# Leading projection tiles of a two-layer backbone: other column pieces, other order of the pieces and of a few small steps

### What does this kernel compute?

```python
def conv_ffn(u, w_up, conv_w, conv_b, w_down, grid):
    h = u @ w_up                                  # (640 x 1024) @ (1024 x 5632)
    h = dwconv3(h, conv_w, conv_b)                # width 3, inside each row of 64 latent tokens
    g, up = jnp.split(h, 2, axis=-1)
    return (jax.nn.gelu(g, approximate=True) * up) @ w_down

def trunk(x, cond, ...):
    for i in range(DEPTH):
        sh1, sc1, g1, sh2, sc2, g2 = modulation(cond, ada_w[i], ada_b[i])
        u = rmsnorm(x, norm_gain[i, 0]) * (1 + sc1) + sh1
        y = mlstm_mixer(u, ...) if i == 0 else retention_mixer(u, ...)
        x = x + g1 * rmsnorm(y, norm_gain[i, 1])
        u = rmsnorm(x, norm_gain[i, 2]) * (1 + sc2) + sh2
        x = x + g2 * rmsnorm(conv_ffn(u, ...), norm_gain[i, 3])
```

### Which lines change?

The four leading tiles take their columns in other pieces. Tiles 0 and 1 go in 256, 256 and 128 columns, tiles 2 and 3 in 256 and 384; before, each went in 256, 64 and 320. The second piece of tile 0 waits for chunks 2 and 3 alone. As the column split in PSUM is now at 256 and not at 320, the readers of these tiles in layer 1 cut there too. With it come a later place of the turns of chunks 0 and 1 in `last_runs`, the step s of chunk 4 ahead of the step u of chunk 3, an earlier turn of the modulation in the out projection of layer 1 (behind run 0 and not run 2 of unit 3), another order of GpSimd's row transfers, and a DMA scratch of 4096 and not 2048. Five small tiles become views of one, and `x_sum` shares the memory of `tok_rstd`.

```diff
-        TURN_BEHIND = {2: 0, 3: 1, 4: 2}
+        TURN_BEHIND = {(0, 3): 0, (0, 4): 1, (1, 4): 2}
         END_STEPS = (...
-                     ("s", 2), ("u", 1), ("x", 3), ("y", 4), ("s", 3), ("u", 2), ("x", 4), ("u", 3), ("s", 4), ("u", 4))
+                     ("s", 2), ("u", 1), ("x", 3), ("y", 4), ("s", 3), ("u", 2), ("x", 4), ("s", 4), ("u", 3), ("u", 4))
...
                     write_rows(2, 1, pre_a[:, 1, :, :])
+                    pool.wait_ge(row_out, 128)
+                    read_pre(2)
                     write_rows(3, 0, post_a[:, 1, :, :])
                     pool.wait_ge(row_out, 160)
-                    read_pre(2)
...
+                            for b, (lo, hi) in enumerate(((0, LEAD), (LEAD, TOK))):
+                                ins = a.activation(qk[:, t, lo:hi], src[:, b, 0:hi - lo], ACT.Copy,
+                                                   scale=1.0 if t < 2 else DK ** -0.5)
+                            ins.then_inc(done, 1)
...
+                        if layer == 1 and (led or early):
+                            for half, (lo, hi) in enumerate(((0, LEAD), (LEAD, TOK))):
+                                ins = a.activation(conv[:, b, lo:hi], src[:, half, 0:hi - lo], ACT.Identity, scale=scale, bias=bias)
...
-                def products(m, spans):
+                def products(m, b, ks=range(KT)):
 
                     w_of = (highs[m // 2], lows[m // 2])
-                    for k in range(KT):
+                    lo, hi = ((0, LEAD), (LEAD, 2 * LEAD if m < 2 else TOK), (2 * LEAD, TOK))[b]
+                    bank, off = ((0, 0), (1, 0), (1, LEAD))[b]
+                    for k in ks:
+                        if b > 0 and m == 0 and k % 4 == 0:
+                            pe.wait_ge(ul_tok, 10 * (gap - 1) + 5 + 2 * b + k // 4)
                         at = ats[m % 2] + k * step
                         for n, (w, x) in enumerate(((w_of[0], u_high), (w_of[0], u_low), (w_of[1], u_high))):
-                            for b, lo, hi in spans:
-                                ins = pe.matmul(outs[m][:, b, lo - b * HALF:hi - b * HALF], w[:, at:at + P], x[:, k, lo:hi],
-                                                start=(k == 0 and n == 0), stop=(k == KT - 1 and n == 2))
+                            ins = pe.matmul(outs[m][:, bank, off:off + hi - lo], w[:, at:at + P], x[:, k, lo:hi],
+                                            start=(k == 0 and n == 0), stop=(k == KT - 1 and n == 2))
...
                 for m in range(2):
-                    products(m, ((0, 0, LEAD),))
+                    products(m, 0)
                 turn_scaled(gap, 3)
                 pe.wait_ge(l_split[1], splits[1].add())
-                products(2, ((0, 0, LEAD),))
+                products(2, 0)
+                products(3, 0)
+                products(0, 1)
                 turn_scaled(gap, 4)
-                products(3, ((0, 0, LEAD),))
-                pe.wait_ge(ul_tok, 10 * (gap - 1) + 10)
-                for m in range(4):
-                    products(m, ((0, LEAD, HALF), (1, HALF, TOK))).then_inc(made[m // 2], 1)
+                products(1, 1)
+                for m in range(2):
+                    products(m, 2).then_inc(made[0], 1)
+                for m in range(2, 4):
+                    products(m, 1).then_inc(made[1], 1)
...
-                        if u == 3 and c == 2:
+                        if u == 3 and c == 0:
                             ada_turn(P_TURN)
...
-    nc = bacc.Bacc("TRN2", target_bir_lowering=False, num_devices=1, dynamic_dma_scratch_size=2048)
+    nc = bacc.Bacc("TRN2", target_bir_lowering=False, num_devices=1, dynamic_dma_scratch_size=4096)
```

More of the change, by code:

```diff
@@ L108, in hybrid_step @@
         wait_here = sb("wait_here", [P, 1])
[L109 to L113, removed]
+        end_mem = sb("end_mem", [P, 5, CH])
+        end_sums, end_base, end_rstd, x_rstd = end_mem[:, 0:2, :], end_mem[:, 2, :], end_mem[:, 3, :], end_mem[:, 4, :]
+        x_sum = tok_rstd
         row_mem = sb("row_mem", [P, 3, D_MODEL])
@@ L1098, in evac_qkv @@
                         out = qk[:, t, :].rearrange("p (b t) -> p b t", b=2)
-                        if led and t >= 2:
-                            a.wait_ge(made[1], outs[1].add())
-                            a.activation(out, lead_more[t - 2], ACT.Copy, scale=DK ** -0.5).then_inc(led_out, 1)
+                        if led:
+                            if t >= 2:
+                                a.wait_ge(made[1], outs[1].add())
+                                src, done = AT[:, 2 * t - 4:2 * t - 2, :], led_out
+                            else:
+                                s = pj(0)
+                                src, done = PJ[:, s, :, :], pj_free[s]
+                            for b, (lo, hi) in enumerate(((0, LEAD), (LEAD, TOK))):
+                                ins = a.activation(qk[:, t, lo:hi], src[:, b, 0:hi - lo], ACT.Copy,
+                                                   scale=1.0 if t < 2 else DK ** -0.5)
+                            ins.then_inc(done, 1)
                         else:
@@ L1289, in convolve @@
                     def convolve(b, src):
-                        a.activation(conv[:, b, :].rearrange("p (b t) -> p b t", b=2), src,
-                                     ACT.Identity, scale=cols[:, ds(t + (COL_CONV + (layer * 3 + 1) * 2 * FT + b * FT), 1)],
-                                     bias=cols[:, ds(t + (COL_CONVB + layer * 2 * FT + b * FT), 1)]).then_inc(conv_begun, 1)
+                        scale = cols[:, ds(t + (COL_CONV + (layer * 3 + 1) * 2 * FT + b * FT), 1)]
+                        bias = cols[:, ds(t + (COL_CONVB + layer * 2 * FT + b * FT), 1)]
+                        if layer == 1 and (led or early):
+                            for half, (lo, hi) in enumerate(((0, LEAD), (LEAD, TOK))):
+                                ins = a.activation(conv[:, b, lo:hi], src[:, half, 0:hi - lo], ACT.Identity, scale=scale, bias=bias)
+                        else:
+                            ins = a.activation(conv[:, b, :].rearrange("p (b t) -> p b t", b=2), src[:, :, 0:HALF],
+                                               ACT.Identity, scale=scale, bias=bias)
+                        ins.then_inc(conv_begun, 1)
                     def gelu():
@@ L1306, in up_pair @@
                                 multiplied_before()
-                            convolve(b, lead_more[b])
+                            convolve(b, AT[:, 2 * b:2 * b + 2, :])
                         gelu()
@@ L1311, in up_pair @@
                         s = pj(s_in)
-                        convolve(0, PJ[:, s, :, 0:HALF])
+                        convolve(0, PJ[:, s, :, :])
                         if early:
@@ L1320, in up_pair @@
                         multiplied_before()
-                        convolve(1, PJ[:, second, :, 0:HALF])
+                        convolve(1, PJ[:, second, :, :])
                         if early:
@@ L1940, in _, with taps @@
                         end_step(2, kind, c, OUT_BANKS[1])
-                def taps(t, b, led=False):
+                def taps(t, b, led=False, early=False):
                     if led:
-                        src, done = lead_more[b], lead_taps
+                        src, done = AT[:, 2 * b:2 * b + 2, :], lead_taps
                     else:
@@ L1948, in taps @@
                         pjn.add()
-                        src, done = PJ[:, s, :, 0:HALF], pj_free[s]
+                        src, done = PJ[:, s, :, :], pj_free[s]
+                    cut = LEAD if layer == 1 and (led or early) else HALF
                     v.wait_ge(conv_begun, cvn.add())
-                    pieces = ((0, 0, 1, PROMPT), (0, PROMPT, (HALF - PROMPT) // GRID_W, GRID_W),
-                              (1, 0, HALF // GRID_W, GRID_W))
+                    pieces = ((0, 0, 1, PROMPT), (0, PROMPT, (cut - PROMPT) // GRID_W, GRID_W),
+                              (1, 0, (TOK - cut) // GRID_W, GRID_W))
                     for tap in (0, 2):
@@ L1957, in taps @@
                             z = src[:, bank, lo:lo + n * w].rearrange("p (r w) -> p r w", w=w)
-                            o = conv[:, b, bank * HALF + lo:bank * HALF + lo + n * w].rearrange("p (r w) -> p r w", w=w)
+                            o = conv[:, b, bank * cut + lo:bank * cut + lo + n * w].rearrange("p (r w) -> p r w", w=w)
                             o, z = (o[:, :, 1:w], z[:, :, 0:w - 1]) if tap == 0 else (o[:, :, 0:w - 1], z[:, :, 1:w])
@@ L1966, in up_pair @@
                 def up_pair(t, tile, slot, led=False, early=False, wide=UNIT):
-                    taps(t, 0, led)
+                    taps(t, 0, led, early)
                     if early:
                         low_weights(slot)
-                    v.wait_ge(*taps(t, 1, led))
+                    v.wait_ge(*taps(t, 1, led, early))
                     v.wait_ge(gelu_ready, gen.add())
@@ L2232, in last_runs @@
                         ins.then_inc(run_done, 1)
```

(4 more changed lines are left out.)

### Where does the old version spend its time?

How to read it: one execution, slowest core, us unless ns; L and a number is a source line. 1 busy time by engine, 2 the same in 40 slices (tenths; PEclk the granted TensorE clock), 3 DMA queues, 4 the chain that set the end, 5 groups by cost and what they waited for, 6 DMA issues and landing times.

```text
span 1963.7 us, 27999 instructions
## 1 busy us (share of the span) xinstructions
PE 1897.6 (97%) x11493; PEld 1710.0 (87%) x11493; DVE 918.6 (47%) x1697; ACT 631.9 (32%) x875; POOL 142.5 (7%) x160
## 2 busy tenths in 40 slices
PE   6999999989999999998999999999979999999998
PEld 5768987769998999878999999997768998899987
DVE  4415446476542556354543343435235563356533
ACT  4323234353332333243322222233134332133312
POOL 3100001400000000021000000010000000000002
PEclk8999999999999999999999999999989999999999
DMA  9843103753422222222232321426421222322221
GB/s 272 336 172 98 54 28 125 250 183 67 126 75 75 70 81 68 83 84 95 70 102 70 103 64 46 123 78 245 163 65 35 74 69 70 97 65 79 71 86 54
DMA packets 189063, 204.65 MB, mean 104 GB/s; under 512 B 7803, under 2 KB 161139, under 8 KB 183987
## 3 DMA queue, kind: packets, MB, share of 16 engines
q1 hardware_dynamic: 177331, 179.55, 29.4%
q0 software_dynamic: 4144, 13.17, 2.0%
q10 hardware_dynamic: 7504, 10.74, 1.6%
HBM read 188.19 MB, written 11.06 MB: 101 GB/s over the span
## 4 chain that ended last, share of the span: by engine, by line
PE 84%; DVE 7%; issue 4%; DMA 2%; POOL 2%; ACT 2%; DVEq 0%; POOLq 0%
PE PJ L2179 40%; PE AT L2209 9%; PE PJ L2407 9%; PE PJ L2209 7%; PE PJ L2378 2%; PE AT L2249 2%; PE AT L2158 1%; PE AT L2605 1%; PE PJ L2190 1%; PE PJ L2249 1%; PE AT L2621 1%; DVE h_both L1515 1%; PE AT L2618 1%; DVE uT L1498 1%; PE AT L2443 1%
## 5 line engine op out<-in xcount | busy, mean ns | idle before, releaser
L2179 PE MATMUL PJ<-h_both,w_high 128*128 128x320 f32 x3584 | 674.6, 310 | 0.0
L2179 PEld LDWEIGHTS PJ<-h_both,w_high 128*128 128x128 f32 x3584 | 562.4, 188 | 3.0 <-issue 1.7
L1960 DVE SCALAR_TENSOR_TENSOR sq<-PJ,cols,sq 128x127 f32<-128x127 f32 (+2 forms) x504 | 189.0, 430 | 245.2 <-ACT sq L1290 234.2
L2179 PE MATMUL PJ<-h_both,w_low 128*128 128x320 f32 x1280 | 291.6, 309 | 0.0
L1546 DVE TENSOR_TENSOR w_low<-ring,w_high 128x2048 fp32r<-128x2048 f32 (+1 forms) x66 | 147.3, 2232 | 168.4 <-ACT w_high L953 168.4
L2179 PEld LDWEIGHTS PJ<-h_both,w_low 128*128 128x128 f32 x1280 | 214.1, 188 | 0.0
L953 ACT ACTIVATE w_high<-ring 128x2048 fp32r<-128x2048 f32 (+1 forms) x66 | 122.6, 1857 | 174.6 <-PE PJ L2209 111.0
L2407 PE MATMUL PJ<-w_high,h_both 128*128 128x256 f32 (+1 forms) x672 | 161.2, 331 | 0.0
L1560 DVE TENSOR_TENSOR ring_low<-ring,w_high 128x2048 fp32r<-128x2048 f32 x36 | 82.3, 2286 | 140.5 <-ACT w_high L971 139.5
L1290 ACT ACTIVATE sq<-PJ,cols 128x640 f32<-128x640 f32 x84 | 74.4, 886 | 202.0 <-PE PJ L2179 194.2
L2407 PEld LDWEIGHTS PJ<-w_high,h_both 128*128 128x128 f32 x672 | 115.3, 191 | 16.5 <-issue 5.2
(11 more groups left out here) (344 smaller groups left out, 2755.5 us busy)
## 6 DMA issues: line engine op xcount, KB each, us to landing
ring<-in_ffn_w_up SPq DMA_DIRECT2D x88, 512.0 KB, 5.1
ring<-in_ret_w_in SPq DMA_DIRECT2D x24, 1024.0 KB, 7.7
hT<-in_ada_w SPq DMA_DIRECT2D x22, 1024.0 KB, 5.9
ring<-in_ffn_w_down SPq DMA_DIRECT2D x40, 512.0 KB, 4.3
ring<-in_ml_w_in SPq DMA_DIRECT2D x12, 1024.0 KB, 9.6
turn<-in_ada_w SPq DMA_DIRECT2D x10, 1024.0 KB, 6.6
ring<-in_ret_w_out SPq DMA_DIRECT2D x6, 1024.0 KB, 5.0
turn<-in_ada_w SPq DMA_DIRECT2D x8, 512.0 KB, 8.1
```

The lines of the kernel that those rows point to most:

```text
L1960: ins = v.scalar_tensor_tensor(o, z, scalar, o, ALU.mult, ALU.add)
L2179: ins = pe.matmul(PJ[:, s, b, 0:HALF], w[:, at + k * step:at + k * step + P], x[:, k, b * HALF:(b + 1) * HALF], start=(k == 0 and n == 0), ...
```

### How long did it take before?

| | |
|---|---|
| median of 3 runs | 1964.45 us (1964.24 to 1967.51) |
| profiled execution | 1965.46 us, span 1963.7 us |
| TensorE (PE) busy | 1897.6 us, 97% |
| VectorE (DVE) busy | 918.6 us, 47% |
| ScalarE (ACT) busy | 631.9 us, 32% |
| chain that ended last | PE 84%, DVE 7%, issue 4% |
| longest wait of PE | line L2224 on DVE line L1507: 18.5 us in 3 times, the longest 10.2 us |
| `lead_tokens` products (L2249), gap 1 | first starts 892.4, last starts 936.7 us |
| the same, gap 2 | first starts 1480.5, last starts 1526.1 us |

### What was expected?

TensorE was taken to bound the kernel, running dry in both gaps. Fewer passes 2 x 5.6, filled waits 2 x 6 and the row read 11 summed to 34 us saved: 1930 us, between 1922 and 1942.

### What happened to the run time?

New time over old: 0.9833, so faster.

| | before | after |
|---|---|---|
| median | 1964.35 us (1962.63 to 1967.51) | 1931.63 us (1930.81 to 1933.56) |
| ratio | | 0.9833, 95% interval 0.9816 to 0.985 |
| profiled span | 1963.7 us | 1929.0 us |
| TensorE busy, matmuls | 1897.6 us, 11493 | 1879.3 us, 11397 |
| TensorE's waits for VectorE's step s, ahead of a turn | 18.5 us in 3 times | none listed |

The account below looks back on a forecast made before the run.

Parts of the forecast that it names:

- The row wait: Gap 2: factor-row read ahead of two unneeded writes, modulation turned earlier; gap 2 moves up about 11 us.
- Fewer matmuls: Leading tiles of both gaps: fewer passes by new column pieces, 5.6 us a gap.
- The wait for chunk 4 filled: Both gaps: tile 3 and tile 0's second piece fill TensorE's wait for chunk 4, 6 us in each gap.
- the slow clock: Gap 1, behind the chunk 4 wait: 8 transposes took 1.97 us; counted as avoided within the 6 us a gap.
- Reading the tiles out of PSUM in two parts and the later turns hide: Doubled evacuations and a later turn of chunk 0 hide; at most 1 us comes back.
- The strongest rival: Both gaps: TensorE waits for weight split and two-part evacuations, row read stays late; near 1970 us, slower 0.02.

### Why the prediction held, and where steps of it missed

The kernel became 32.7 us faster (1964.35 to 1931.63 us), where 34 us were forecast, from three causes of like size. Two lie at the leading tiles of the two gaps: fewer matmuls, 10.6 us, and TensorE's wait for chunk 4 filled with other pieces, 11.6 us. The third is that VectorE no longer waits in gap 2 for the DRAM read of factor rows, 11.1 us: from the squaring of chunk 0's last bank to its step x it took 12.74 us before and 1.61 us after. With the row order, the place of the modulation and the DMA scratch put back the kernel took 1941.6 us.

- **The row wait, forecast 11 us: 11.1 us in the traces.** The size was right and the reason only in part. The forecast was that reading ahead of two writes that the read doesn't need, and turning the modulation earlier, lands it in time. With the read alone put back behind all four writes the kernel took 1932.0 us, and in its trace the step x came 1.62 us behind the squaring, no difference. What the forecast left out is the DMA scratch. At 2048 each write of 4 KB left 10 us behind the last; at 4096 three left within 3 us, and even behind all four writes the read landed some 3 us early. So the order of the read was not needed beside the larger scratch and the earlier modulation. Whether one of the three would do alone is open, and that the scratch sets the spacing is argued from timelines. The late rows are needed by step s alone, but VectorE waited for them ahead of the whole gap.
- **Fewer matmuls, forecast 5.6 us a gap: 5.3 us.** The columns from 256 on took 24.8 us in 192 matmuls before and 19.47 us in 144 after. A matmul of 384 columns cost 0.175 us where 0.170 was taken, and those of 128 and 256 columns 0.114 us in the mean, as taken. Splitting the 384 columns into 192 and 192 cost 2.35 us in each gap at 0.112 us a matmul, and one of 256 columns took 0.120 us, so below some 256 columns the price is nearly all one of the matmul and not of its columns. The Trainium skill, "TensorE: Matmul & The Clock Gate", section "LDWEIGHTS (loading the stationary operand)", gives a weight load of 128 columns by a formula that comes to 107 ns, an estimate by that page. If that load sets the floor, the 0.112 to 0.114 us here agree with it within some 7%.
- **The wait for chunk 4 filled, forecast 6 us a gap: 4.9 us in gap 1 and 6.7 in gap 2.** These are the 10.2 and 12.0 us by which the gaps shrank, less the 5.3 of the matmuls. The size of gap 1 fell short because the slow clock, which the forecast took as avoided, was only moved: behind an idle stretch of 2.73 us ahead of the turn of chunk 2, the first 48 matmuls of the leading tiles took 7.26 us in gap 1, at a granted clock down to 0.50, and 5.76 us in gap 2. That is 1.5 of the 1.8 us between the gaps. With the new pieces in the old order the kernel took 1942.5 us, TensorE stood still 3.4 and 4.1 us, and the two gaps were 3.8 and 5.8 us longer. The other 2.0 us of the 11.6 no run isolates; the later turns of chunks 0 and 1 were never put back alone. That the step s of chunk 4 moved ahead had no part in it: put back alone it gave 1930.4 us.
- **Reading the tiles out of PSUM in two parts and the later turns hide, forecast at most 1 us back: none was seen.** Behind the leading tiles of gap 2 both kernels take 437.2 us to the end, and retention between the gaps 508.6 and 508.5 us.
- **The strongest rival**, that shorter leading tiles outrun the split of the next weights, didn't come: the first matmul behind them starts at once in both gaps.

The sum of the traces is 11.1 + 2 x 5.3 + 4.9 + 6.7 = 33.3 us, and 1.2 us of the 34.7 us between the two spans lie ahead of gap 1. Profiled executions of the changed kernel and of its six variants, which compute the same there, reach that point between 866.3 and 870.0 us, so 1.2 us are within what executions differ by.

### What carries over to other kernels?

Cut a product into as few pieces as the arrival of its operand allows: here a piece of 64, 128 or 192 columns cost 0.11 us a matmul and one of 256 only 0.12, so the 64-column piece was nearly pure loss. Let each piece wait only for the chunks it reads, and put the pieces that need no new chunk ahead of the instruction that does wait. Where a small read back from DRAM gates a stage, look at when each of the writes ahead of it is issued, for their spacing can matter more than their order: 10 us apart with a scratch of 2048, three within 3 us with 4096. And let each step wait only for the rows it uses.

### What did the runs show that was not expected?

- **A busy TensorE can lose its clock.** With the 384 columns of two tiles done as 64 and then 320, the granted clock fell from 1.00 to 0.50 (the level of 1.2 GHz, from 2.4) behind some 18 matmuls of 64 columns back to back, with TensorE busy without a hole. In gap 1 it was busy 2.20 of 2.20 us at the fall and then 6.50 of 6.50 us at 0.50. The next run of 24 such matmuls kept 1.00, and one of four executions took 1941.1 us at a mean clock of 0.993, the others 1944.8 to 1947.8 us at 0.988 or 0.989, so the fall seems not to come each time. The same 64-column matmuls alternating with 320-column ones kept 1.00 in the kernel before (1502 to 1514 us), and so did runs of 128 and 192 columns. The cause is open. The Trainium skill, "TensorE: Matmul & The Clock Gate", section "What's actually happening", says that the clock follows how busy the engine has lately been, and puts the low level behind idle time. Here there was no idle time ahead of the fall, so the trace disagrees with the second, and it decides. The first it can't test, as the profile calls a stretch of matmuls busy whatever their columns.
- **An idle stretch need not cost the clock.** With the old order of the pieces, TensorE was busy 0.60 of 4.00 us ahead of chunk 4 in gap 1 and kept 1.00 behind it; after 0.12 busy of 4.20 us in gap 2 it ran at 0.79 and then 0.64. The idle stretch of 2.7 us ahead of the turn of chunk 2 in gap 1 stands in the traces of the changed kernel and of all six variants. In six of these seven the clock fell behind it, and in one it stayed at 1.00, the one with the read, the modulation and the scratch put back.
- **Writes of 4 KB to scattered single elements took longer than the reads of 512 KB behind them**: 10.3 and 10.6 us by the median to landing against 6.6 us, with the small scratch. The Trainium skill, "DMA: Bandwidth & Descriptors", section "Rules for kernel authors", says that a strided last dimension lowers to one descriptor per element. The times would fit that, but the profile counts 32 packets for such a write and not its elements, and no run here changed the layout, so the cause isn't shown.
